# A Mamba-2 layer with mixture of experts: the last two experts' rows summed by TensorE, plain fp32 for half of one expert's up units, and an output projection by 512 columns

### Which function is being tuned?

```python
mod = silu(c) @ ada_w + ada_b                  # sh1, sc1, g1, sh2, sc2, g2
y = ssd_mixer(x * (1 + sc1) + sh1, ...)        # 4 groups of 512 columns, then y @ w_out (2048 x 1024)
x = layer_norm(ALPHA * x + (1 + g1) * y, ln1_g, ln1_b)
hin = x * (1 + sc2) + sh2
eid, wts = route(hin, router_w, router_b)      # two experts of one group of four, for each token
# each expert, on the rows routed to it:
gate, up = split(xb @ w_up[e])                 # 1024 x 2048
yb = ((silu(gate) * up) @ w_down[e]) * weight  # 1024 x 1024
y = sum of both experts' rows of each token
x = layer_norm(ALPHA * x + (1 + g2) * y, ln2_g, ln2_b)
```

### What was edited?

It has three parts, and some semaphores are merged. First, the results of the last two blocks are no longer scattered. `ydram` is cleared early, the rows of the other blocks are loaded back and added to `x1` by GpSimd, and TensorE sums in PSUM, for each tile of 128 tokens: `x1` by the identity, the second to last block's rows (split in high and low) and the last block's rows (plain fp32), each through a selection matrix that puts a row back at its token. VectorE takes statistics and normalises out of PSUM. The last tile is finished and stored in two halves. Second, up units 0 to 3 of the second expert are loaded to `raw` and multiplied in plain fp32 (`moe_second`), units 4 to 7 as before; that block is taken out of the loop. Third, the output projection of the first three groups goes over halves of 512 columns, in units of two of the four k chunks.

```diff
@@ sync: output projection, second expert, tail
-                    sp.dma_start(stage[...].rearrange("p (k n) -> p k n", k=4), wo_v[:, ds(g, 1), :, q * 256:(q + 1) * 256]...)
+                    n, kk = q // 2, q % 2
+                    sp.dma_start(stage[...].rearrange("p (k n) -> p k n", k=2), wo_v[:, ds(g, 1), 2 * kk:2 * kk + 2, n * 512:(n + 1) * 512]...)
...
-            load_up(1, 0)
-            load_up(1, 1)
+            load_up(1, 4)
+            load_up(1, 5)
...
+            for i in range(4):
+                sp.wait_ge(s_wu, AHEAD + i + 1)
+                load_raw(i, 1)
...
-            for t in range(TT):
-                sp.dma_start(xt[:, t, :], ydram[t * P:(t + 1) * P, :]).then_inc(ld_first, 16)
-            sp.wait_ge(s_wl, moe_unit(final, MU + RING - 1))
-            sp.wait_ge(ld_sc, 16 * final + 32)
-            for t in range(TT):
-                sp.dma_start(ytok[:, t, :], ydram[T + t * P:T + (t + 1) * P, :]).then_inc(ld_y[t], 16)
-            for t in range(TT):
+            for t in range(TT):
+                if t == 1:
+                    sp.wait_ge(s_hp, 2 * final + 4)
+                sp.dma_start(xt[:, t, :], ydram[t * P:(t + 1) * P, :]).then_inc(ld_y[t], 16)
+                sp.dma_start(second[t], ydram[T + t * P:T + (t + 1) * P, :]).then_inc(ld_y[t], 16)
+                if t == 1:
+                    sp.wait_ge(s_wl, moe_unit(final, MU + RING - 3))
+                    ...  # rows of ln2_g, ln2_b
+            for t in range(TT - 1):
                 sp.wait_ge(s_done, t + 1)
                 sp.dma_start(out[0, t * P:(t + 1) * P, :], xt[:, t, :]).then_inc(ld_out, 16)
+            for n in range(2):
+                ...  # the last tile in halves of 512 columns
@@ gpsimd
-            pool.memset(oacc, 0.0)
+            pool.memset(oacc, 0.0).then_inc(s_const, 1)
+            pool.wait_ge(s_const, CONSTS + 1)
+            for a in range(2):
+                pool.dma_start(ydram.rearrange("(a t p) n -> p a t n", a=2, p=P)[:, a], oacc).then_inc(ld_zero, 16)
...
             widen(E - 1, final)
-            scatter(final - 1, yblk)
+            def back_rows(e):
+
+                for t in range(TT):
+                    op = pool.tensor_scalar((sel, extra)[e][:, t, :], iota, tokt[:, e, t:t + 1], None, ALU.is_equal)
+                op.then_inc(s_sel, 1)
...
             pool.wait_ge(s_x1p, 2 * final + 2)
-            pool.wait_ge(ld_sc, 16 * final + 16)
+            pool.wait_ge(ld_sc, 16 * final)
             pool.sem_inc(s_first, 1)
-            scatter(final, ylast)
+            for t in range(TT):
+                pool.wait_ge(ld_y[t], 32)
+                pool.tensor_tensor(x1[:, t, :], x1[:, t, :], xt[:, t, :], ALU.add).then_inc(s_sum, 1)
+                pool.wait_ge(s_sum, 2 * t + 1)
+                pool.tensor_tensor(x1[:, t, :], x1[:, t, :], second[t], ALU.add).then_inc(s_sum, 1)
@@ scalar
+            act.wait_ge(s_ye, final + 1)
+            act.wait_ge(s_wu, moe_unit(final + 1, 1))
+            act.activation(rows2[:, 0, :], yblk, ACT.Identity).then_inc(s_lasth, 1)
@@ vector: output projection, tail
-                for q in range(0 if last else OU):
-                    for j in range(2):
-                        ...
-                            op = dve.scalar_tensor_tensor(o, ps[:, 6 + j, (t % 2) * 256:(t % 2 + 1) * 256], rstd4[:, t:t + 1], o, ALU.mult, ALU.add)
+                for n in range(0 if last else 2):
+                    for t in range(TT):
+                        ...
+                        o = oacc[:, t, n * 512:(n + 1) * 512]
+                        dve.scalar_tensor_tensor(o, bank(out_bank(t)), rstd4[:, t:t + 1], o, ALU.mult, ALU.add).then_inc(s_oacc, 1)
...
-            evacuate(final, moe_unit(final + 1, RING), ylast, 0)
-            dve.wait_ge(ld_first, 16 * TT)
-            for t in range(TT):
-                dve.tensor_tensor(x1[:, t, :], x1[:, t, :], xt[:, t, :], ALU.add).then_inc(s_half, 1)
+            dve.wait_ge(s_lasth, 1)
+            dve.tensor_tensor(rows2[:, 1, :], yblk, rows2[:, 0, :].bitcast(F32), ALU.subtract).then_inc(s_lastl, 1)
+            dve.wait_ge(s_wu, moe_unit(final + 1, RING))
+            for n in range(2):
+                dve.scalar_tensor_tensor(ylast[:, n * 512:(n + 1) * 512], bank(n), wslot[:, ds(final, 1)], modr[:, 3, n * 512:(n + 1) * 512],
+                                         ALU.mult, ALU.mult).then_inc(s_ye, 1)
+            def stats(t):
+
+                dve.wait_ge(s_row, t + 1)
+                for n in range(2):
+                    op = dve.bn_stats(st6[:, t, n, :], bank(row_bank[t] + n))
+                link(op)
+                dve.bn_aggr(mv[:, t, :], st6[:, t].rearrange("p s n -> p (s n)")).then_inc(s_var1, 1)
+            ...  # finish(t) reads PSUM in place of xt
@@ tensor
-                            for k in range(4):
-                                mm(to, ysplit[:, 0, k, tt], wh[:, k, :], start=(k == 0), stop=False)
+                        for k2 in range(2):
+                            k = 2 * kk + k2
+                            mm(bank(out_bank(t)), ysplit[:, 0, k, tt], wh[:, k2, :], start=(k == 0), stop=False)
+                            ...
+            def moe_second():
+                ...
+                for i in range(4):
+                    ...
+                        raw_unit(i, range(4), extra).then_inc(s_wu, 1)
+                    if i == 1:
+                        pe.wait_ge(s_xel, 4)
+                        turn_hidden(0)
+                for i in range(4, DC):
+                    ...  # as in moe
+            def row_sums(t):
+
+                pe.wait_ge(s_sum, 2 * t + 2)
+                if t == 3:
+                    pe.wait_ge(s_ye, final + 3)
+                for n in range(2):
+                    mm(bank(row_bank[t] + n), ident, x1[:, t, n * 512:(n + 1) * 512], start=True, stop=False)
+                if t == 0:
+                    pe.wait_ge(s_sel, final + 5)
+                    pe.wait_ge(s_lastl, 1)
+                for n in range(2):
+                    for s in range(2):
+                        mm(bank(row_bank[t] + n), sel[:, t, :], rows2[:, s, n * 512:(n + 1) * 512], start=False, stop=False)
+                for n in range(2):
+                    if t == 0:
+                        pe.wait_ge(s_ye, final + 2 + n)
+                    op = mm(bank(row_bank[t] + n), extra[:, t, :], ylast[:, n * 512:(n + 1) * 512], start=False, stop=True)
+                op.then_inc(s_row, 1)
```

More of the change, by code:

```diff
@@ L178, in build @@
         half = ExitStack()
-        place = space(half, "moe", 20488, F32)
+        place = space(half, "moe", 21000, F32)
         hid = place(D)
@@ L193, in build @@
         yblk = place(D)
+        second = [xg, hid, lnr[:, 0, :], lnr[:, 1, :]]
+        extra = place(4 * P).rearrange("p (t s) -> p t s", t=TT)
         xfull = yblk.rearrange("p (k s) -> p k s", k=DC)
@@ L196, in build @@
         nbf = place(2)
+        tokl = place(2)
+        tokt = place(2 * TT).rearrange("p (e t) -> p e t", e=2)
         r3 = lambda w, n=E: place(w * n).rearrange("p (t e) -> p t e", e=n)
@@ L287, in build @@
         wo_bank = lambda i: (0, 1, 4)[i % 3]
+        out_bank = lambda t: (6, 7, 2, 3)[t]
         turn_bank = lambda h: 6 + h % 2
         x_banks = (0, 6, 7, 1)
+        row_bank = (2, 4, 6, 0)
         ctx.enter_context(nc.allow_non_contiguous_dma("columns of a few constants"))
@@ L448, in _ @@
             mod_piece(DC - 1)
-            load_up(1, 2)
-            load_up(1, 3)
+            load_up(1, 6)
+            load_up(1, 7)
             sp.wait_ge(s_lg, 2 * TT)
@@ L462, in load_rest @@
             def load_rest(b, up_e, dn_e):
-                for i in range(RING, MU):
+                for i in range(DC if isinstance(b, int) else RING, MU):
                     sp.wait_ge(s_wl, moe_unit(b, i) - RING + 1)
@@ L469, in load_rest, with load_next @@
                         load_down(dn_e, i - DC)
-            with sp.Fori(1, final) as b:
-                load_rest(b, sp.snap(b % E), sp.snap((b + (E - 1)) % E))
-                up_n = sp.snap((b + 1) % E)
+            def load_next(b, up_n):
                 for i in range(RING):
@@ L476, in _ @@
                     load_up(up_n, i)
+            load_rest(1, 1, 0)
+            load_next(1, 2)
+            with sp.Fori(2, final) as b:
+                load_rest(b, sp.snap(b % E), sp.snap((b + (E - 1)) % E))
+                load_next(b, sp.snap((b + 1) % E))
             load_rest(final, E - 1, E - 2)
@@ L859, in gates @@
             def gates(b):
-                if isinstance(b, int):
+                if isinstance(b, int) and b == 0:
                     act.wait_ge(s_gate0, 1)
@@ L867, in moe_first @@
             def moe_first():
-                high(1, 0)
-                high(1, 1)
                 gates(0)
-                rows_high(1, 0)
+                high(1, 4)
+                act.wait_ge(s_xgt, 2 + 1)
+                act.activation(extra, bank4(4), ACT.Identity).then_inc(s_xeh, 1)
```

(120 more changed lines are left out.)

93 lines of the change are left out of this document (52 added, 41 removed).

### What does the profiler show before the change?

How to read it: one execution, slowest core, us unless ns; L and a number is a source line. 1 busy time by engine, 2 the same in 40 slices (tenths; PEclk the granted TensorE clock), 3 DMA queues, 4 the chain that set the end, 5 groups by cost and what they waited for, 6 DMA issues and landing times.

```text
span 1126.7 us, 15699 instructions
## 1 busy us (share of the span) xinstructions
PE 1020.6 (91%) x5210; PEld 827.8 (73%) x5210; DVE 913.7 (81%) x992; ACT 618.5 (55%) x598; POOL 501.9 (45%) x308
## 2 busy tenths in 40 slices
PE   0788999989999997999999999999999999999960
PEld 0567779868977986874888777888888788878750
DVE  6695994896599467884898988999898998888958
ACT  1353463355245335452667676777667676677630
POOL 1333654555365445105644365355653576315310
PEclk9888999999999999999999999999999999999985
DMA  9222623533352345674799999999999999999963
GB/s 357 82 73 77 185 58 104 158 112 93 112 166 76 93 132 189 261 254 166 290 356 357 356 381 351 360 373 366 376 356 342 375 367 370 357 341 358 359 230 149
DMA packets 101755, 279.39 MB, mean 248 GB/s; under 512 B 9961, under 2 KB 57233, under 8 KB 84319
## 3 DMA queue, kind: packets, MB, share of 16 engines
q1 hardware_dynamic: 95850, 270.65, 66.6%
q0 software_dynamic: 4496, 8.19, 2.0%
q10 hardware_dynamic: 1382, 0.21, 0.1%
HBM read 274.51 MB, written 12.58 MB: 255 GB/s over the span
## 4 chain that ended last, share of the span: by engine, by line
DMA 20%; DVE 17%; PE 16%; issue 10%; ACT 6%; DVEq 0%; POOL 0%; SPq 0%; ACTq 0%; POOLq 0%
DMA moe<-in_moe_w_down 10%; DVE moe_r L1227 10%; DMA moe<-in_moe_w_up 9%; ACT moe_r L829 5%; PE ps L1796 2%; DVE moe_r L1338 2%; DVE moe L1332 2%; PE ps L1473 1%; PE ps L1475 1%; PE ps L1474 1%; PE ps L1554 1%; DVE moe_r L1324 1%; DMA moe<-ydram 1%; PE ps L1727 1%; PE ps L1728 1%
## 5 line engine op out<-in xcount | busy, mean ns | idle before, releaser
L1227 DVE TENSOR_TENSOR moe_r<-moe,moe_r 128x2048 fp32r<-128x2048 f32 x184 | 426.3, 2337 | 54.9 <-ACT moe_r L829 54.4
L829 ACT ACTIVATE moe_r<-moe 128x2048 fp32r<-128x2048 f32 x184 | 353.2, 1926 | 172.4 <-DMA moe<-in_moe_w_up 93.3
L1776 PE MATMUL ps<-moe_r 128*128 128x512 f32 x736 | 217.3, 400 | 5.6 <-DVE moe_r L1227 5.2
L1778 PE MATMUL ps<-moe_r 128*128 128x512 f32 x736 | 210.5, 390 | 0.0
L1780 PE MATMUL ps<-moe_r 128*128 128x512 f32 x736 | 210.0, 390 | 0.0
L527 POOL TENSOR_TENSOR ssd_r<-ssd,ssd_r 128x1024 fp32r<-128x1024 f32 x56 | 137.4, 2456 | 132.1 <-ACT ssd_r L652 127.7
L1776 PEld LDWEIGHTS ps<-moe_r 128*128 128x128 f32 x736 | 133.5, 188 | 38.0 <-DVE moe_r L1227 12.4
L1778 PEld LDWEIGHTS ps<-moe_r 128*128 128x128 f32 x736 | 138.2, 188 | 30.0
L1780 PEld LDWEIGHTS ps<-moe_r 128*128 128x128 f32 x736 | 138.2, 188 | 30.0
L605 POOL DMA_INDIRECT ydram<-moe,moe_i x16 | 34.0, 2123 | 256.8 <-DVE moe L1344 228.8
L1473 PE MATMUL ps<-ssd_r 128*128 128x512 f32 x320 | 130.7, 409 | 5.7 <-DVE ssd L970 4.8
(11 more groups left out here) (283 smaller groups left out, 1575.6 us busy)
## 6 DMA issues: line engine op xcount, KB each, us to landing
moe<-in_moe_w_up SPq DMA_DIRECT2D x120, 1024.0 KB, 6.8
moe<-in_moe_w_down SPq DMA_DIRECT2D x64, 1024.0 KB, 7.2
ssd<-in_ssd_w_in SPq DMA_DIRECT2D x40, 512.0 KB, 4.0
ssd<-in_ada_w SPq DMA_DIRECT2D x30, 512.0 KB, 3.8
ssd<-in_ssd_w_out SPq DMA_DIRECT2D x16, 512.0 KB, 3.6
raw<-in_moe_w_up SPq DMA_DIRECT2D x8, 1024.0 KB, 8.7
ssd<-in_ada_w SPq DMA_DIRECT2D x4, 1024.0 KB, 9.5
early<-in_ada_w SPq DMA_DIRECT2D x4, 1024.0 KB, 11.5
```

The lines of the kernel that those rows point to most:

```text
L829: act.activation(wr[:, i % RING, 0, :], ring[:, i % RING, :], ACT.Identity).then_inc(s_wh, 1)
L1227: dve.tensor_tensor(wr[:, i % RING, 1, :], ring[:, i % RING, :], wr[:, i % RING, 0, :].bitcast(F32), ALU.subtract).then_inc(s_wl, 1)
L1776: mm(to[i], xh, wh[i], start=start, stop=False)
L1778: mm(to[i], xh, wl[i], start=False, stop=False)
```

### How long did it take before?

| what | value |
|---|---|
| median of three runs | 1129.68 us |
| profiled execution, its own time / its span | 1128.63 / 1126.7 us |
| TensorE, VectorE, ScalarE, GpSimd busy | 91%, 81%, 55%, 45% of the span |
| TensorE busy from 540 to 1087.5 us | 538.56 us of 547.5, DMA share 0.95, 357 GB/s |
| TensorE, VectorE busy from 170 to 215 us (end of group 0) | 45.00, 24.70 us of 45.00, DMA share 0.39 |
| GpSimd, one operation on 128x1024 (L527) | 2456 ns |
| from 1104 to 1127 us | VectorE busy 19.18 us, TensorE 0 |

### What happened to the run time?

Faster: a run takes 1.1% less time than it did.

| what | before | changed |
|---|---|---|
| median of four runs | 1129.72 us (1127.06 to 1135.64) | 1119.35 us (1114.22 to 1123.46) |
| ratio, 95% interval | | 0.9891 [0.9856, 0.9926] |
| profiled execution / its span | 1128.63 / 1126.7 us | 1123.46 / 1121.7 us |

The change makes the kernel 10.4 us faster by the medians. The ratio of the table stands for 12.3 us, and its interval for 8.4 to 16.3 us. It is read by stretches: a stretch begins and ends at the same instruction in both kernels.

What follows compares the result with a forecast made beforehand. TensorE and the weight stream were taken to share the bound from 540 to 1087.5 us, with stores, loads and VectorE behind. Terms -15 - 4 + 1.5 took 1129.7 to 1112 us, range 1105 to 1120.

Steps and rivals of the forecast that it cites:

- 15 us saved at the end: Tail behind the last down projection: scatters leave it, row loads go about 20 us earlier; output landed near 1111.5, not 1126.7.
- 4 in the output projection: First three groups: 192 matmuls of 256 columns become 96 of 512, 23.0 against 21.6 us a group, 4 us less.
- 1.5 lost in the second expert: Second expert: plain fp32 products cost TensorE 3.4 us more, partly given back; 1 to 2 us net, 1.5 in the sum.
- first tile ready near 1091: Tail: the first token tile's sums ready near 1091 us, with 4.4 us of TensorE per tile and GpSimd adding from roughly 1080.
- What follows the first tile's readiness: Tail: last tile ready near 1104.5, VectorE about 4.4 us per tile and done near 1109, output landed near 1111.5 us.
- the return: Second expert: two more units loaded ahead give some back out of the 9 us that TensorE idles later.
- way to a slower kernel: Row loads and clearing compete with weights, TensorE stalls, GpSimd needs 4 us an addition, tail gain eaten: 1134 us; slower 0.03.

### Why was the prediction nearly right, and which terms were off?

The forecast was 1112 us (1105 to 1120), made of 15 us saved at the end, 4 in the output projection and 1.5 lost in the second expert. The time is 1119.35 us: faster as said and inside the range, near its upper end, 10.4 us saved for 17.7 forecast.

**The main cause is the tail, and in it the time at which the rows are loaded and added.** With tail and clearing put back alone, the other two parts kept, the kernel took 1128.6 us; before the change it took 1129.7 and with the whole change 1119.4. The new tail without the other two parts took 1121.2, 9.0 us below the kernel before. By the traces, 38.6 us from the last expert product to the end became 27.1. Of these 11.5 us, 8.7 come ahead of the first tile's statistics (they began 15.3 us behind the last product before, 6.6 after: no scatter to land, loads and additions beside the experts) and 2.8 behind it (23.3 against 20.5 us; VectorE has one addition of 1.2 us less for each of the three later tiles). When the loads behind the last weights were held until the experts' last product, 35.8 us were left and the kernel took 1128.7 us. So the overlap is worth 8.7 us of the 11.5 (1.5 of them stood in slower matmuls behind TensorE's wait), and what the summing on TensorE saves without it is 2.8 us of the trace, too little to be told in the kernel's time.

**The term that was mis-sized is "first tile ready near 1091".** That is 2.9 us behind the last expert product of the kernel before; it came 6.6 us behind. Two things were missed. First, the whole of the first tile's work on TensorE, 4.4 us, stands behind the experts' products, since it comes after them in the program; the forecast left 2.9 us there. With GpSimd's additions for the first tile left out, the statistics still began 4.5 us behind. Second, the rows were not added by then. The forecast had the loads leave 20 us earlier than before, near 1070, and GpSimd begin near 1080, 8 us ahead of the last product. But in the kernel before, the issue of the last weight load ended only at 1072.7 us, 15.4 us ahead of that product. In the changed kernel it ended at 1079.6, 15.0 us ahead, because this load waits for a buffer that VectorE frees, and the row loads followed right behind it. They landed 9.5 us later, and GpSimd began 4.8 us ahead of the last product. Its two additions then took 3.59 and 2.87 us, where the forecast had 2.46 each and most later ones took 2.0. They held TensorE up for 1.8 us. Leaving them out cut the tail from 27.1 to 25.0 us. In the kernel with the new tail alone GpSimd had the first tile added 1.3 us ahead of the last product, and there the tail was 25.1 us with all additions made. What follows the first tile's readiness was forecast as 20.5 us and measured as 20.5, in part by luck: VectorE's work was forecast as 18 us and took 17.4, the last store and the end 2.5 and took 3.1.

**The output projection was right.** 192 matmuls of 256 columns against 96 of 512 were to save 4 us on a TensorE that never waits there. The stretch over three groups went from 221.5 to 217.2 us, and with the old form put back alone to 221.6; that kernel took 1123.75 us, 4.4 more than the changed one. Between the two kernels that keep the old second expert the difference was 5.1 us (1121.2 against 1116.1).

**The second expert cost twice the net that was forecast.** The product prices held: 16 plain products at 0.89 us for three split ones at 0.225 each, 3.4 us forecast, 3.1 measured (70.2 us in place of 67.1 up to the first block's result). What failed is the return: units loaded ahead were to give back about half in later waits. With the second expert put back, the kernel was 3.3 us faster by the medians (1116.1 us), and 2.6 us faster where the old projection was kept (1121.2 against 1123.75). Each time the intervals overlap, but the five traces with the new second expert took 70.1 or 70.2 us up to the first block's result and the three without it 66.8 to 67.8. No return shows, so by the traces and the medians this part of the change loses time.

**What is left stays open.** Tail, projection and second expert by the traces give -11.5 - 4.3 + 3.1 = -12.7 us, against 10.4 by the medians and 8.4 to 16.3 by the interval. The experts' loop between the first and the fifteenth block result, with equal work in all kernels, took 505.7 to 514.8 us in eight profiled executions: 507.5 and 507.6 in the two with the old tail, 505.7 to 514.8 in the six with the new one. Whether the clearing slows this stretch by a microsecond or two is therefore open. The row loads show no such cost: with them held back it took 513.6 us, and in the changed kernel TensorE was busy for 14.43 of the 14.60 us from 1080 us on, while they ran. The other way to a slower kernel that the forecast named, TensorE stalled by row loads, is thus not borne out at that place. Group 0's projection began anywhere between 175.8 and 181.3 us, with and without the clearing, so no cost of the clearing can be shown either; a kernel without the clearing but with the new tail was not tried. Nor was one with the second block back in the loop.

The forecast's way to a slower kernel also had GpSimd at 4 us an addition beside a busy VectorE. The effect is real, 3.6 and 2.9 us in the changed kernel and up to 3.9 with the new tail alone, but only on the additions that overlap a VectorE operation with two SBUF inputs, and the gain stood it.

### What carries over to other kernels?

Behind the last product, count what still has to land, and move the loads and the additions that do not depend on that product to run beside it: here that was worth nearly all of a 1% gain, and the same sums on TensorE with late loads were worth nothing measurable in the kernel's time. Date the early loads by the trace: here they stand in the program behind the last weight load, which left 15 us before the end of the last product. New products that stand behind a busy stretch of TensorE in the program cost their whole length there, 4.4 us here, even if half of their inputs are ready earlier. Where TensorE is busy 98% of a stretch, no return of a head start of its weights could be seen, and trading work of VectorE for work of TensorE cost TensorE's price, 3 us here.

### What did the runs show of the hardware?

GpSimd and VectorE held each other up where both worked on two SBUF inputs. In the timeline of VectorE and then of GpSimd in the changed kernel (start us, us, engine, line):

```profile
1089.19 2.29 DVE L1281 TENSOR_TENSOR moe_r<-moe,moe_r 128x2048 fp32r<-128x2048 f32 x1 [0.36 <-ACT moe_r L880]
1091.40 3.02 DVE L1459 TENSOR_TENSOR moe_r<-moe,moe_r 128x1024 fp32r<-128x1024 f32 x1
```

```profile
1089.77 3.58 POOL L679 TENSOR_TENSOR both<-both,moe 128x1024 f32<-128x1024 f32 x1 [13.46 <-DMA moe<-ydram]
1093.42 2.86 POOL L681 TENSOR_TENSOR both<-both,moe 128x1024 f32<-128x1024 f32 x1
1096.25 1.99 POOL L679 TENSOR_TENSOR both<-both,moe 128x1024 f32<-128x1024 f32 x1
```

GpSimd's first addition began during VectorE's L1281, which ended at 1091.48, and ended 1.87 us after that, close to the 1.99 of an addition alone. VectorE's L1459 then began inside that addition and ended 1.07 us after it, and GpSimd's second addition ended 1.86 us after L1459. With the row loads held back no addition ran beside it, and the same VectorE operation took 1.22 us. With the first tile's additions left out, VectorE began 0.08 us ahead of GpSimd and kept its 1.22 us; the addition took 3.00 us and ended 1.86 us behind it (VectorE's row, then GpSimd's):

```profile
1086.75 1.22 DVE L1460 TENSOR_TENSOR moe_r<-moe,moe_r 128x1024 fp32r<-128x1024 f32 x1
```

```profile
1086.83 3.00 POOL L680 TENSOR_TENSOR both<-both,moe 128x1024 f32<-128x1024 f32 x1 [12.02 <-DMA moe<-ydram]
```

The Trainium skill, "SBUF — State Buffer", section "Who interferes with whom", says that a VectorE instruction with two SBUF inputs contends with a GpSimd instruction that reads SBUF, and calls the port pair that they share an exclusive lock; these rows agree with a wait rather than a shared rate. VectorE's L1478 of the first tile (from 1102.72), which reads one of its two tensors from PSUM, took 1.28 us beside an addition of 1.99 us, so neither was held up. Between them the two delays on GpSimd are about 2.5 us, more than the 1.8 us for which the first tile's additions held TensorE up; a kernel without the delays was not tried.

The identity products of the first tile, which waited for nothing in the run without its additions, started at 1089.95 us, when the last expert product was through. The Trainium skill, "TensorE: Matmul & The Clock Gate", section "Step-by-step: what each phase is for", says that matmuls stay in program order while weight loads may be pulled ahead; this start agrees.

TensorE's clock fell while it waited for late rows. With the row loads held back it was idle for 9.4 us from 1091.3; the granted clock of the windows from 1096 to 1102 us is 0.50, which is 1.2 GHz, and the first four identity matmuls took 3.49 us. At a granted clock of 1.00, which is 2.4 GHz, they took 1.96 us in the changed kernel and 1.72 where TensorE came straight from the experts. Such a fall does not need a long wait, and it does not follow every short one: over a gap of 1.8 us the changed kernel's clock stayed at 1.00, while with the old output projection put back it was 0.50 from 1095 to 1098 us, behind a gap of 1.9 us, and the same four matmuls took 3.64 us. That kernel's tail was 28.3 us instead of 27.1.

```profile
1094.85 3.64 PE ps L1968 x4
```

The windows of the run with late loads (from:to, us, then busy time of PE, PEld, DVE, ACT and POOL, granted clock, DMA share, GB/s):

```profile
1096.00:1100.00 4.00, 0.00 (x0) 0.00 (x0) 0.00 (x0) 0.00 (x0) 3.42 (x2) 0.50 1.02 380
1100.00:1102.00 2.00, 1.28 (x2) 0.80 (x3) 0.00 (x0) 0.00 (x0) 2.00 (x2) 0.50 1.00 332
...
1104.00:1107.00 3.00, 3.00 (x10) 1.70 (x9) 0.05 (x1) 0.00 (x0) 2.86 (x3) 1.00 0.84 337
```
